# Softmax denominators of an attention layer from sums of two key blocks made on VectorE

**Profiler page.** The page is one execution under the profiler, slowest core; times in us unless marked ns, Lnnn a source line. Parts: engine busy times, 40 slices in busy tenths (PEclk is TensorE's granted clock), DMA queues, the critical chain, the costliest instruction groups (busy, mean ns, idle before and its releaser), DMA issues.

```text
span 3249.3 us, 58762 instructions; the slowest of 8 cores (3240.1 to 3249.3 us)
## 1 busy us (share of the span) xinstructions
PE 3190.2 (98%) x19216; PEld 1462.2 (45%) x19216; DVE 2109.5 (65%) x3367; ACT 1408.3 (43%) x2164; POOL 687.7 (21%) x774
## 2 busy tenths in 40 slices
PE   7999999999999999999999999999999999999998
PEld 3444444444444444444444444444444444444443
DVE  4778784855747557574466767678566476485675
ACT  4556542433324334243777676763233242242331
POOL 5665602112022120220000000001121220211202
PEclk9999999999999999999999999999999999999999
DMA  8899988779899997695455554459556355573551
GB/s 154 164 181 189 171 222 250 224 174 236 208 240 219 190 260 220 189 229 180 150 182 178 174 169 156 160 163 297 180 174 207 133 183 181 163 220 132 171 207 64
DMA packets 210375, 612.86 MB, mean 189 GB/s; under 512 B 112144, under 2 KB 112400, under 8 KB 167824
## 3 DMA queue, kind: packets, MB, share of 16 engines
q1 hardware_dynamic: 202608, 541.81, 53.1%
q0 software_dynamic: 7472, 67.29, 15.7%
HBM read 558.88 MB, written 138.94 MB: 215 GB/s over the span
## 4 chain that ended last, share of the span: by engine, by line
PE 89%; DVE 4%; issue 2%; DMA 2%; SPq 1%; ACT 1%; POOL 1%; DVEq 0%; POOLq 0%; ACTq 0%
PE psb L326 36%; PE psb L492 18%; PE psb L511 13%; PE psb L334 10%; PE psb L648 2%; PE psb L425 2%; PE psb L470 1%; PE psb L606 1%; PE psb L611 1%; PE psb L634 1%; PE psb L480 1%; SPq L1402 1%; DMA R<-res 1%; PE psb L378 1%; PE psb L640 1%
## 5 line engine op out<-in xcount | busy, mean ns | idle before, releaser
L326 PE MATMUL psb<-xb,ring 128*128 128x512 bf16 x6368 | 1380.4, 379 | 4.3 <-DMA ring<-wsrc 2.8
L326 PEld LDWEIGHTS psb<-xb,ring 128*128 128x128 bf16 x6368 | 622.6, 98 | 757.0 <-issue 7.5
L794 ACT ACTIVATE cb<-psb,zero,vec 128x512 f32<-128x512 f32 x352 | 273.1, 776 | 842.9 <-PE psb L326 840.5
L492 PE MATMUL psb<-ring,gbuf 128*128 128x512 bf16 x2640 | 572.2, 379 | 2.9 <-DVE ple L1070 2.9
L492 PEld LDWEIGHTS psb<-ring,gbuf 128*128 128x128 bf16 x2640 | 258.1, 98 | 315.1 <-issue 4.3
L900 DVE TENSOR_TENSOR R<-R,psb 128x512 f32<-128x512 f32 x128 | 83.2, 679 | 462.8 <-PE psb L492 445.4
L855 ACT ACTIVATE Pt<-psb,zero 128x1024 bf16<-128x1024 f32 (+3 forms) x312 | 329.4, 1077 | 101.0 <-PE psb L611 98.5
L1253 POOL TENSOR_TENSOR rs<-mv,epst 128x1 f32<-128x1 f32 x128 | 37.3, 292 | 1499.7 <-DVE mv L908 1499.7
L786 ACT ACTIVATE ge<-cb,vec 128x512 f32<-128x512 f32 x352 | 253.2, 719 | 228.1 <-DVE cb L1008 227.9
L1284 POOL TENSOR_TENSOR R<-R,alpha_t 128x1024 f32<-128x1024 f32 x64 | 149.5, 2357 | 763.8 <-DMA R<-res 763.8
L1005 DVE SCALAR_TENSOR_TENSOR cb<-psb,vec,cb 128x511 f32<-128x511 f32 x352 | 263.6, 749 | 48.4 <-ACT gh L798 15.3
(11 more groups left out here) (123 smaller groups left out, 3070.3 us busy)
## 6 DMA issues: line engine op xcount, KB each, us to landing
ring<-wc SPq DMA_DIRECT2D x304, 1024.0 KB, 7.0
res<-R SPq DMA_DIRECT2D x96, 512.0 KB, 8.0
R<-res SPq DMA_DIRECT2D x96, 512.0 KB, 11.4
wc<-wsrc POOLq DMA_DIRECT2D x44, 1024.0 KB, 15.2
zrow<-zn SPq DMA_DIRECT2D x96, 256.0 KB, 10.3
ring<-wc SPq DMA_DIRECT2D x32, 768.0 KB, 16.3
X<-xN SPq DMA_DIRECT2D x32, 512.0 KB, 13.6
out<-R SPq DMA_DIRECT2D x31, 512.0 KB, 3.5
```

Of the source, the lines that this page charges most:

```text
L326: i = pe.matmul(ps[b], lhsT=w[:, kc * 512 + col:kc * 512 + col + 128], rhs=src[:, kc, :], start=kc == 0, stop=kc == 7)
L492: i = pe.matmul(ps[bs[tb]], lhsT=gbuf[:, j, tb * 128:tb * 128 + 128], rhs=slot(L)[:, j8 * 512:j8 * 512 + 512], start=j == 0, stop=j == NFF ...
L794: act.activation(out=cb[j % 3][:, :], in_=ps[b], func=AF.Identity, bias=zero[:, :], scale=vcol(dw, 2 * NFF + j)).then_inc(*c_act.up((s, t, ...
```

**Timings so far.**

| what | value |
|---|---|
| time, median of 3 runs | 3249.17 us (3248.89 to 3249.96) |
| span of the profiled execution | 3249.3 us (its own time is not given apart) |
| TensorE matmuls busy | 3190.2 us, 98% of the span |
| VectorE busy | 2109.5 us, 65% |
| ScalarE busy | 1408.3 us, 43% |
| GpSimd busy | 687.7 us, 21% |
| chain that ended last | TensorE 89%, VectorE 4% |
| L648 (ones), TensorE | 624 matmuls, from 1513.0 to 2174.0 us |
| L1114 (`Pt` times `Bt`), VectorE | 312 operations, 668 ns on average |
| granted TensorE clock, mean of core 2 | 0.998 |

**Task.**

```python
def one_chunk(args):
    qc, c = args
    kb = lax.dynamic_slice_in_dim(k, c * CHUNK, BAND, axis=1)
    vb = lax.dynamic_slice_in_dim(v, c * CHUNK, BAND, axis=1)
    sc = jnp.einsum('bqhd,bkhd->bhqk', qc, kb).astype(jnp.float32) * scale + bias
    ...
    pr = jax.nn.softmax(sc, axis=-1).astype(vb.dtype)
    return jnp.einsum('bhqk,bkhd->bqhd', pr, vb)
```

**Modification.** The ones are no longer multiplied with every unit's `Pt`. VectorE adds `Pt` of units 0 and 1, and of units 2 and 3, into one of two new bf16 buffers `Psum`, right after the product of the second; where, in tile 0, the first unit has more queries, it copies these. TensorE multiplies the ones with each sum ahead of the next round's values, and with unit 4 by itself. ScalarE now waits for the sum, too, before it writes a buffer `Pt` again.

```diff
--- before.py
+++ after.py
@@ -202,6 +202,7 @@
     Vt = alloc("Vt", [8, D], BF16)
     qT = alloc("qT", [8, T], BF16)
     Pt.append(alloc("Pt3", [2, T], BF16))
+    Psum = [alloc("Psum%d" % i, [2, T], BF16) for i in range(2)]
 
     def vcol(name, c=0):
         b0 = VEC_COLS[name] + c
@@ -220,6 +221,8 @@
     unit_at = {u: n for n, u in enumerate(units)}
     lastu = lambda t: 4 if t else 3
     qlo = lambda t, i: 0 if t else 128 * i
+    twos = [(t, p, k) for t in range(NT) for p in range(8) for k in range(2)]
+    two_at = {u: n for n, u in enumerate(twos)}
 
     with ExitStack() as st:
         C = lambda name: Count(st, nc, table, name)
@@ -276,12 +279,18 @@
         ra_pool = C("ra_pool")
         pb_dve = C("pb_dve")
         pv_pe = C("pv_pe")
+        ps_dve = C("ps_dve")
+        den_pe = C("den_pe")
         dn_pe = C("dn_pe")
         rec_act = C("rec_act")
         block = st.enter_context(nc.Block())
 
         def release(L, key):
             table["rel", L] = key
+
+        def summed_read(m):
+            t, p, k = twos[m]
+            return B.filled(("pd", t, p)) if t == 0 and k == 1 else den_pe.at(m)
 
         def released(L):
             if "final" not in table:
@@ -612,17 +621,38 @@
                                       rhs=qT[r, p, lo:512], start=True, stop=True, skip_group_check=True)
                 j.then_inc(B.full[2 * d], 1)
 
+            owed = []
+
+            def denominators(t, p, i):
+
+                b, m = (0, 0)
+                if i == 1:
+                    b, m = B.take_at(("pd", t, p), 5)
+                    if m:
+                        pe.wait_ge(B.free[5], m)
+                if i == 4:
+                    src, q0 = Pt[unit_at[t, p, 4] % 4], 0
+                else:
+                    m2 = two_at[t, p, i // 2]
+                    src, q0 = Psum[m2 % 2], qlo(t, i - 1)
+                    pe.wait_ge(*ps_dve.at(m2))
+                for hp in range(2):
+                    j = pe.matmul(ps[5][hp * 64:hp * 64 + 64, q0:512], lhsT=ones64[:, :], rhs=src[:, hp, q0:512], start=i == 1,
+                                  stop=i == lastu(t), skip_group_check=True, tile_position=(0, hp * 64))
+                j.then_inc(*((B.full[5], 1) if i == lastu(t) else den_pe.up(two_at[t, p, i // 2])))
+
             def weigh(n):
 
                 t, p, i = units[n]
                 lo = 128 * i
                 pt = Pt[n % 4]
                 first, last = i == 0, i == lastu(t)
+                if i in (0, 2, 4) and owed:
+                    denominators(*owed.pop())
                 if first:
-                    for nm, q in (("po", 4), ("pd", 5)):
-                        b, m = B.take_at((nm, t, p), q)
-                        if m:
-                            pe.wait_ge(B.free[q], m)
+                    b, m = B.take_at(("po", t, p), 4)
+                    if m:
+                        pe.wait_ge(B.free[4], m)
                 if p in (0, 4) and i == 0:
                     for tb in range(4):
                         pe.wait_ge(*B.emptied(("vt", t, p // 4, tb)))
@@ -640,14 +670,11 @@
                         j = pe.matmul(ps[4][r, 0:lo], lhsT=Vt[:, (t - 1) % 2 * 4 + i - 1, h * 64:h * 64 + 64],
                                       rhs=pt[:, hp, 0:lo], start=False, stop=last, skip_group_check=True,
                                       tile_position=(0, hp * 64))
-                if last:
-                    j.then_inc(B.full[4], 1)
-                q0 = qlo(t, i)
-                for hp in range(2):
-                    r = slice(hp * 64, hp * 64 + 64)
-                    j = pe.matmul(ps[5][r, q0:512], lhsT=ones64[:, :], rhs=pt[:, hp, q0:512], start=first, stop=last,
-                                  skip_group_check=True, tile_position=(0, hp * 64))
-                j.then_inc(*(((B.full[5], 1)) if last else pv_pe.up(n)))
+                j.then_inc(*((B.full[4], 1) if last else pv_pe.up(n)))
+                if i in (1, 3):
+                    owed.append((t, p, i))
+                if i == 4:
+                    denominators(t, p, 4)
 
             def prologue():
                 pe.wait_ge(*xb_land[nxb("C", 0) % 2].at(nxb("C", 0)))
@@ -849,7 +876,11 @@
                         b, m = B.of(("sc", n))
                         if n >= 4:
                             t4, p4, i4 = units[n - 4]
-                            act.wait_ge(*(B.filled(("pd", t4, p4)) if i4 == lastu(t4) else pv_pe.at(n - 4)))
+                            if i4 == 4:
+                                act.wait_ge(*B.filled(("pd", t4, p4)))
+                            else:
+                                act.wait_ge(*(B.filled(("po", t4, p4)) if i4 == lastu(t4) else pv_pe.at(n - 4)))
+                                act.wait_ge(*ps_dve.at(two_at[t4, p4, i4 // 2]))
                         act.wait_ge(B.full[b], m + 1)
                         q0 = qlo(t, i)
                         act.activation(out=Pt[n % 4][:, :, q0:512], in_=psx[n % 2][:, :, q0:512], func=AF.Exp,
@@ -1113,6 +1144,16 @@
                         dve.wait_ge(*B.emptied(("sc", n)))
                         dve.tensor_tensor(out=pt[:, :, q0:512], in0=pt[:, :, q0:512],
                                           in1=Bt[:, 2 * p:2 * p + 2, c0 + q0:c0 + 512], op=ALU.mult).then_inc(*pb_dve.up(n))
+                        if i in (1, 3):
+                            m2 = two_at[t, p, i // 2]
+                            two, qb = Psum[m2 % 2], qlo(t, i - 1)
+                            if m2 >= 2:
+                                dve.wait_ge(*summed_read(m2 - 2))
+                            dve.wait_ge(*pb_dve.at(n))
+                            if qb < q0:
+                                dve.tensor_copy(out=two[:, :, qb:q0], in_=Pt[(n - 1) % 4][:, :, qb:q0])
+                            dve.tensor_tensor(out=two[:, :, q0:512], in0=Pt[(n - 1) % 4][:, :, q0:512], in1=pt[:, :, q0:512],
+                                              op=ALU.add).then_inc(*ps_dve.up(m2))
                         if i >= 2 and t > 1 and p < 2:
                             z_step("C", t - 2, 3 * p + 4 + i)
                         if i and t == 0 and p < 4:
```

**Estimate beforehand.** The prediction took TensorE to set the pace in attention: 3249 us, less 26 us of ones matmuls, plus 8 us of waits in pairs with layer norm, plus 2 us of small waits, gave 3233 us, 8 times in 10 between 3223 and 3246 us.

**After the run.** The edit cost 1.3% of the run time.

The kernel took 3284.04 us (median of 4 runs, 3281.44 to 3314.26), the kernel before beside it 3249.57 us (3248.89 to 3250.37): the ratio is 1.0127, 95% interval 1.0068 to 1.0186, so 34.5 us slower by the medians. The 3314.26 us run had a lower granted clock on one die (0.980 to 0.988) and widens the interval; in what follows, runs with one die so disturbed are left out, and where too few of the kernel before remained for a ratio (the last two experiments), the single times are given.

The account below looks back on a forecast made before the run.

Parts of the forecast that it names:

- the denominators themselves come a round late and should find their sums ready: In attention, the ones matmuls placed a round later were to find VectorE's sums already made; no wait was priced.
- 8 narrower pairs that save 1.7 us: In tile 0, four narrowing couples of ones become two, about 0.2 us in each of 8 pairs, 1.7 us.
- TensorE sets the pace, 0.44 us a pair are saved: In attention TensorE is always busy; five couples of ones become three in 56 pairs, saving 0.44 us each, 24.6 us.
- The adds vanish in pairs without layer norm: There VectorE is busy 5.92 of 10.50 us, so its adds fit idle time and the whole 0.44 us stays.
- The adds hold TensorE in the 26 pairs with layer norm: VectorE's adds delay the copy to kT; TensorE waits at the v group 0.2 to 0.4 us a pair, 8 us.
- the prediction had 17 us: Gain left in tiles 1 to 7 after the forecast wait in the pairs with layer norm: 17 us.
- The way to a slower end that the prediction named: VectorE holds TensorE over 1.2 us in each of 26 layer norm pairs, 31 against 26 us: 3255 us; slower had 0.09.
- 0.75 us for an add: On VectorE, each add waits for its own engine's product and takes 0.75 us, two a pair, 1.5 us.

Follow-up runs that it names:

- the last two experiments: Changed kernel with tile 0 as before: without VectorE's adds, 3226.6 to 3230.8 us; with sums only in 30 pairs without layer norm, 3235.9 to 3236.4 us.

**Why the prediction was wrong.**

The time came out 34.5 us above that of the kernel before, where 16 us less had been forecast.

**What caused it.** In tile 0 a pair of heads has four key blocks and no fifth one. There the change multiplies the ones with a pair's last sum only ahead of the next pair's values, one round of projections later than before. The denominators are then finished right before the values matmul whose PSUM bank they must free (by way of ScalarE's reciprocal and VectorE's product `ao`), so TensorE idles 2.7 to 3.1 us in each pair, and ScalarE, waiting up to 9.2 us for them, holds back its exps and copies. Tile 0 went from 65.5 us to 105.2 us: 29 us of it more idle TensorE and 10.5 us more busy time at a mean granted clock of 0.87 in place of 1.00. The slower stretches stand behind idle time of TensorE, though not behind every such wait: after 2.71 us of idle time, ended at 1590.24, sixteen couples of projections took 5.33 us; after 2.70 us, ended at 1579.04, the same work took 3.64 us, as it does at 2.4 GHz. With only that last couple of ones moved a round later, and no adds at all, the kernel before took 3276.8 to 3280.3 us (ratio 1.0079) and its tile 0 87.7 us. With only that sum's ones put back behind its own values, the changed kernel took 3248.9 to 3255.8 us (ratio 0.9999) and its tile 0 took 70.0 us. That is the main cause, shown from both sides. The second part is that the first sum of a pair, too, is read a round late: VectorE waits up to 3.75 us for its sum buffer and copies k out late, and the v projections, which need that bank, wait 1.2 to 2.4 us. This cost 5.6 us by itself (tile 0 took 70.0 us, against 64.4 us with no sums made in it) and 17 us on top of the other (105.2 against 88.1 us).

**The step that failed.** The prediction said that "the denominators themselves come a round late and should find their sums ready". They did find them ready. It asked what the late matmuls wait for and not who waits for them, and treated tile 0 as 8 narrower pairs that save 1.7 us. The code before had the answer: ScalarE's reciprocal for pair p - 1 stands ahead of its exp of unit 2, and VectorE's `ao` ahead of its product with unit 2. In tiles 1 to 7 the fifth block's ones close the sum at once; in tile 0 nothing does. That step was off by 41 us (39.7 lost, 1.7 to be won).

**TensorE sets the pace, 0.44 us a pair are saved: right in kind, a little too large in all.** The prediction priced two couples of ones at 0.22 us each, 24.6 us for 56 pairs. Where VectorE has time, the step from pair to pair fell from 10.84 us to 10.41 or 10.43 us. The Trainium skill, "TensorE: Matmul & The Clock Gate", Part 1, "Wait — 56ns, not 53.3ns?", gives 215.7 ns from start to start for a 512-column matmul at the full clock. The trace agrees: 0.43 us for two couples, each of which runs side by side in one such time. Even without adds, though, tiles 1 to 7 were only 21.0 us shorter (591.7 to 570.7 us): the first step of tile 1 and the last three of tile 7 together took 35.8 us before and 36.2 us without adds.

**The adds vanish in pairs without layer norm: right.** With sums in those 30 pairs alone the kernel took 3235.9 to 3236.4 us, beside 3248.8 and 3251.2 us before, and tiles 1 to 7 fell by 12.7 us, 0.42 us a pair. Taking the adds out changed the steps of these pairs by 0.4 us in all (309.7 to 309.3 us).

**The adds hold TensorE in the 26 pairs with layer norm: right in kind, too small.** The prediction put a wait of 0.3 us a pair, 8 us in all, at the v group. Taking the adds out (the ones then read half of the weights) shortened tiles 1 to 7 by 13.9 us, 13.5 us of it in these pairs, 0.52 us each. VectorE became busy for 10.36 of 11.08 us, so its delay doesn't end with the v group: the bank of L927 is late too (0.29 us), and the next pair begins with VectorE still behind. Without adds those pairs gained 8.3 us, with them they lost 5.6 us. The whole of tiles 1 to 7 is worth 7.1 us (591.7 to 584.6 us), where the prediction had 17 us; with tile 0 kept as before the kernel took 3242.2 to 3244.5 us (ratio 0.9978).

**The way to a slower end that the prediction named was another one.** It had VectorE hold TensorE for over 1.2 us in each pair with layer norm, for 3255 us. From tile 2 to tile 6 such a pair lost at most 0.7 us (11.5 against 10.8 us), and the four of a tile 0.3 to 0.7 us together; one pair of the last tile lost 2.3 us (11.0 against 8.7 us).

**What to carry to other kernels.**

Before matmuls are moved later, list who waits for their result and what stands behind that wait in an in-order queue; that they find their own operands ready says nothing. Do this once for each shape of the loop: the short first tile had no later block whose ones closed the sum early, and 8 of 64 pairs cost more than five times what the other 56 could give (39.7 against 7.1 us). And where an engine is to take over work from the pacing one, do it by stretch: at 5.9 us busy of 10.5 us two adds of 0.7 us were free, at 8.5 us they cost more than the 0.43 us a pair that they saved.

**What the runs showed of the hardware.**

Two short, separate waits did not add up. Reading a pair's last sum a round late cost 23.7 us of tile 0 by itself, reading the first sum late 5.6 us, and both together 40.8 us, 11.5 us more. Of this 8.5 us was busy time of TensorE, the same matmuls at a lower granted clock, and 3.0 us idle time. With gaps of 2.7 to 3.1 us and of 1.2 to 2.4 us between blocks of 2 to 6 us of matmuls the granted clock of tile 0 was 0.87. Where mainly the gaps of about 3 us were left it was 0.96 (in the kernel before with only the last ones moved) and 0.94 (in the changed kernel with the first sum's ones at once), and the kernel before had 1.00 with 5.1 us idle in all. The same gap was not always followed by a lower clock, so these are readings of this kernel and no rule.

An operation of VectorE that reads what the one before it wrote costs more than its share. Where the add waited for the product (both 128x1024 in bf16, 0.69 us each), it started 0.80 us after the product's start (1921.52 and 1922.32 in the changed kernel, core 5); the copy behind it, which did not need the add, started 0.61 us after it. The prediction had put 0.75 us for an add, so this is a small part of its error.
